# Seven expert rows of each hgrn phase added by VectorE instead of TensorE, and phase 0's side work spread over more slots

### What does this kernel compute?

```python
def peer_ffn(xn, w_q, sub_keys, u_tab, v_tab):
    ...
        q = (xb @ w_q).reshape(PEER_BLOCK, PEER_HEADS, 2, PEER_HALF).astype(jnp.float32)
        s = jnp.einsum('phcd,hckd->phck', q, keys_f)
        sv, si = lax.top_k(s, PEER_TOPK)
        ...
        expert = i1 * PEER_N_KEYS + i2
        gates = jax.nn.softmax(cv, axis=-1)
        u = u_tab[expert]
        act = jax.nn.gelu(jnp.einsum('pd,phkd->phk', xb, u).astype(jnp.float32), approximate=False)
        return jnp.einsum('phk,phkd->pd', (gates * act).astype(xb.dtype), v_tab[expert])
```

### What does the change do?

Three slot tables of phase 0 change: an attention group begins every 23 slots instead of 19, and the projections of two router pairs take 16 and 24 slots instead of 6 each. In phases 1 and 2, seven slots each (59, 61, 72, 74, 76, 79, 81) are vector rows: ScalarE makes the coefficient but no diagonal, TensorE leaves the row out, and VectorE adds coefficient times `v` to `h` one slot later, after the dot product of the next row. The release of a ring slot, and the diagonals' numbering, count the two kinds of rows apart.

```diff
--- before.py
+++ after.py
@@ -42,7 +42,7 @@
 
 HEAD = 8
 ATTN_HEAD = -6
-ATTN_PERIOD = 19
+ATTN_PERIOD = 23
 HGRN_PERIOD = 20
 MIXED = 105
 UNITS = 5
@@ -61,9 +61,9 @@
 
 
 SECOND = Pair(spread((120, 128)), 0, 1, (3, 5) + spread((8, 17)), 13)
-THIRD = (Pair(spread((22, 28)), 28, 29, spread((32, 43)), 39),
+THIRD = (Pair(spread((12, 28)), 28, 29, spread((32, 43)), 39),
          Pair(spread((0, 5), (7, 8)), 10, 11, spread((17, 23), (32, 37)), 33))
-FOURTH = (Pair(spread((41, 47)), 47, 48, spread((52, 63)), 60),
+FOURTH = (Pair(spread((40, 64)), 64, 65, spread((68, 79)), 76),
           Pair(spread((22, 28)), 28, 29, (37, 39, 40, 41, 42, 52, 53, 54, 55, 57, 59), 55))
 HEAD_DVE = {0: tuple(range(111, 118)), 1: tuple(range(118, 125))}
 
@@ -95,6 +95,21 @@
               (1, 0): (1, 2), (1, 1): (0, 2), (1, 2): (1, 3), (1, 3): (0, 3),
               (2, 0): (1, 4), (2, 1): (0, 4), (2, 2): (1, 5), (2, 3): (0, 5),
               (3, 0): (0, 5), (3, 1): (1, 5), (3, 2): (0, 6), (3, 3): (1, 6)}
+
+
+VECTOR_ROWS = ((), (59, 61, 72, 74, 76, 79, 81), (59, 61, 72, 74, 76, 79, 81), ())
+
+
+def vector_row(n):
+    return n % PER in VECTOR_ROWS[n // PER]
+
+
+def vector_rows(n):
+    return sum(vector_row(m) for m in range(n))
+
+
+def tensor_rows(n):
+    return n - vector_rows(n)
 
 
 def heads_at(tile, i):
@@ -243,6 +258,7 @@
         zeros_ready, cleared, warm_ready = sem("zeros_ready"), sem("cleared"), sem("warm_ready")
         half_rows, half_square, half_out = sem("half_rows"), sem("half_square"), sem("half_out")
         dots_ready, diag_ready, slots_free = sem("dots_ready"), sem("diag_ready"), sem("slots_free")
+        coef_ready, v_added = sem("coef_ready"), sem("v_added")
         a_stash = sem("a_stash")
         a_proj, a_v, a_rope, a_qkT_ps, a_qkT = sem("a_proj"), sem("a_v"), sem("a_rope"), sem("a_qkT_ps"), sem("a_qkT")
         a_score, a_nm, a_exp = sem("a_score"), sem("a_nm"), sem("a_exp")
@@ -421,8 +437,10 @@
                     pool.wait_ge(r_done, n // TOPK + 1)
                 if n < RING and k < 6:
                     pool.wait_ge(a_proj, ITERS + ring_groups(k))
-                if n >= RING:
-                    pool.wait_ge(slots_free, n - RING + 1)
+                if n >= RING and vector_row(n - RING):
+                    pool.wait_ge(v_added, vector_rows(n - RING) + 1)
+                elif n >= RING:
+                    pool.wait_ge(slots_free, tensor_rows(n - RING) + 1)
                 pool.indirect_dma_start(
                     out=ring[:, k * 2 * D:(k + 1) * 2 * D], out_offset=None, in_=experts,
                     in_offset=bass.IndirectOffsetOnAxis(ap=idx[:, q:q + 1], axis=0),
@@ -545,10 +563,14 @@
                 link(act.activation(gel[:, k:k + 1], dots[:, k:k + 1], ACT.Gelu))
                 if k == 0:
                     act.wait_ge(r_gate, n // TOPK + 1)
+                if vector_row(n):
+                    copy(coef[:, k:k + 1], gate[:, q:q + 1], scale=gel[:, k:k + 1]).then_inc(coef_ready, 1)
+                    return
                 link(copy(coef[:, k:k + 1], gate[:, q:q + 1], scale=gel[:, k:k + 1]))
-                if n >= DIAGS:
-                    act.wait_ge(slots_free, n - DIAGS + 1)
-                copy(diag[:, n % DIAGS], ident[:], scale=coef[:, k:k + 1]).then_inc(diag_ready, 1)
+                m = tensor_rows(n)
+                if m >= DIAGS:
+                    act.wait_ge(slots_free, m - DIAGS + 1)
+                copy(diag[:, m % DIAGS], ident[:], scale=coef[:, k:k + 1]).then_inc(diag_ready, 1)
 
             def beside(p, q):
                 tile = 1 - own_tile(p)
@@ -643,7 +665,7 @@
             warm_table(2)
             act.wait_ge(half_rows, 1)
             act.activation(mix[:, 0:HALF], acc[:, 0:HALF], ACT.Square, accum_out=ss2[:, 0:1]).then_inc(half_square, 1)
-            act.wait_ge(slots_free, PHASES * PER)
+            act.wait_ge(slots_free, tensor_rows(PHASES * PER))
             act.activation(mix[:, HALF:D], acc[:, HALF:D], ACT.Square, accum_out=ss2[:, 1:2]).then_inc(ss_ready, 1)
             norm_sqrt(norm_at(3, 1), rstd[:])
             act.wait_ge(rstd_ready, norm_at(3, 1) + 1)
@@ -936,11 +958,23 @@
                 dve.wait_ge(slot_in[k], 16 * (n // RING + 1))
                 dve.tensor_tensor_reduce(out=u_rows(k), in0=u_rows(k), in1=xn[:, tile], scale=1.0, scalar=0.0,
                                          op0=ALU.mult, op1=ALU.add, accum_out=dots[:, n % TOPK:n % TOPK + 1]).then_inc(dots_ready, 1)
+                if n and vector_row(n - 1):
+                    add_row(n - 1)
+
+            def add_row(n):
+                tile, k = own_tile(n // PER), slot_of(n)
+                c = n % TOPK
+                dve.wait_ge(coef_ready, vector_rows(n) + 1)
+                if vector_rows(n):
+                    dve.wait_ge(v_added, vector_rows(n))
+                dve.scalar_tensor_tensor(h[:, tile], v_rows(k), coef[:, c:c + 1], h[:, tile], ALU.mult, ALU.add).then_inc(v_added, 1)
 
             def beside(p, q):
                 tile = 1 - own_tile(p)
                 if q == 1 and p:
-                    dve.wait_ge(slots_free, p * PER)
+                    dve.wait_ge(slots_free, tensor_rows(p * PER))
+                    if vector_rows(p * PER):
+                        dve.wait_ge(v_added, vector_rows(p * PER))
                     add_up(tile, acc[:])
                 elif q == 3 and p:
                     norm_ims(norm_at(p, 0))
@@ -1283,8 +1317,10 @@
                         route_project(p * UNITS + unit, c, range(max(first - c * KT, 0), min(end - c * KT, KT)))
 
             def foreground(n):
-                p, k = n // PER, slot_of(n)
-                pe.wait_ge(diag_ready, n + 1)
+                p, k, m = n // PER, slot_of(n), tensor_rows(n)
+                if vector_row(n):
+                    return
+                pe.wait_ge(diag_ready, m + 1)
                 if n % PER == 0 and p:
                     pe.wait_ge(h_ready, evacuations(p))
                 if n == 3 * PER:
@@ -1292,7 +1328,7 @@
                         nc.tensor.matmul(acc[:, j * HALF:(j + 1) * HALF], ident[:], h[:, 1, j * HALF:(j + 1) * HALF],
                                          start=True, stop=True, skip_group_check=True)
                 for j in range(2):
-                    last = nc.tensor.matmul(acc[:, j * HALF:(j + 1) * HALF], diag[:, n % DIAGS], v_rows(k)[:, j * HALF:(j + 1) * HALF],
+                    last = nc.tensor.matmul(acc[:, j * HALF:(j + 1) * HALF], diag[:, m % DIAGS], v_rows(k)[:, j * HALF:(j + 1) * HALF],
                                             start=n % PER == 0 and p < 3, stop=True, skip_group_check=True)
                     if n == PHASES * PER - 1 and j == 0:
                         last.then_inc(half_rows, 1)
```

### What did one profiled run look like?

The page is one execution under the profiler, slowest core; times in us unless marked ns, Lnnn a source line. Parts: engine busy times, 40 slices in busy tenths (PEclk is TensorE's granted clock), DMA queues, the critical chain, the costliest instruction groups (busy, mean ns, idle before and its releaser), DMA issues.

```text
span 1540.8 us, 15954 instructions
## 1 busy us (share of the span) xinstructions
PE 1382.1 (90%) x5002; PEld 751.2 (49%) x5002; DVE 1061.6 (69%) x2557; ACT 666.9 (43%) x1902; POOL 560.3 (36%) x519
## 2 busy tenths in 40 slices
PE   8998989897989898989998999999999979877776
PEld 5663544442555564555455666556455635222222
DVE  3478597754877778676687879867668697764544
ACT  3235354643553344534455335454355444343333
POOL 0034433453333233334543333333353345433431
PEclk9999999999999999999999999999999999999999
DMA  9189999999999999999999999999999999999996
GB/s 369 78 360 415 388 358 389 421 422 421 422 421 423 422 422 422 423 420 390 395 422 425 420 420 410 422 422 421 385 419 422 421 422 421 421 422 421 422 421 264
DMA packets 82996, 616.40 MB, mean 400 GB/s; under 512 B 9760, under 2 KB 10336, under 8 KB 13152
## 3 DMA queue, kind: packets, MB, share of 16 engines
q0 software_dynamic: 73728, 536.90, 84.7%
q1 hardware_dynamic: 8464, 77.97, 12.2%
q10 hardware_dynamic: 720, 0.52, 0.1%
HBM read 614.31 MB, written 1.05 MB: 399 GB/s over the span
## 4 chain that ended last, share of the span: by engine, by line
PE 42%; DMA 30%; DVE 18%; ACT 8%; issue 2%; POOL 0%; DVEq 0%; ACTq 0%
DMA ring<-experts,idx 29%; PE acc L1295 24%; DVE ring L937 8%; PE rbank L1253 4%; PE ab L1185 2%; PE acc L1055 2%; PE ab L1189 2%; ACT diag L436 2%; ACT L545 1%; PE y L1066 1%; ACT coef L436 1%; PE cbank L1253 1%; PE ab L1253 1%; DVE mix L759 1%; DMA ring<-attn_in 1%
## 5 line engine op out<-in xcount | busy, mean ns | idle before, releaser
L1295 PE MATMUL acc<-ring,diag 128*128 128x512 f32 x2048 | 987.5, 610 | 144.2 <-ACT diag L436 142.4
L426 POOL DMA_INDIRECT ring<-experts,idx x512 | 558.8, 1091 | 904.4 <-PE acc L1295 844.6
L937 DVE CUSTOM_DVE_ANT_0 ring<-ring,xn 128x1024 f32<-128x1024 f32 x512 | 624.1, 1223 | 302.2 <-DMA ring<-experts,idx 291.4
L1295 PEld LDWEIGHTS acc<-ring,diag 128*128 128x128 f32 x2048 | 361.2, 191 | 572.3 <-ACT diag L436 284.0
L545 ACT ACTIVATE gel<-dots 128x1 f32<-128x1 f32 x512 | 103.4, 202 | 710.9 <-DVE dots L937 709.6
L436 ACT ACTIVATE diag<-ident,coef 128x128 f32<-128x128 f32 x512 | 205.7, 402 | 19.4 <-PE acc L1295 2.7
L436 ACT ACTIVATE coef<-gate,gel 128x1 f32<-128x1 f32 x512 | 150.9, 295 | 16.6
L1253 PEld LDWEIGHTS rbank<-xTs,wroute 128*128 128x128 f32 x640 | 80.6, 192 | 28.7 <-issue 27.3
L1253 PE MATMUL rbank<-xTs,wroute 128*128 128x128 f32 x640 | 81.1, 275 | 0.9 <-DVE xTs L675 0.9
L1185 PEld LDWEIGHTS ab<-xTs,wmix 128*128 128x128 f32 x512 | 66.1, 194 | 18.7 <-issue 18.7
L1185 PE MATMUL ab<-xTs,wmix 128*128 128x128 f32 x512 | 68.4, 277 | 0.0
(11 more groups left out here) (224 smaller groups left out, 968.7 us busy)
## 6 DMA issues: line engine op xcount, KB each, us to landing
wmix<-hgrn_in SPq DMA_DIRECT2D x14, 2048.0 KB
wroute<-route_w SPq DMA_DIRECT2D x12, 2304.0 KB
ring<-experts,idx POOLq DMA_INDIRECT x512
wmix<-hgrn_out SPq DMA_DIRECT2D x7, 1024.0 KB
ring<-attn_in SPq DMA_DIRECT2D x3, 1536.0 KB, 8.6
wmix<-attn_out SPq DMA_DIRECT2D x4, 1024.0 KB, 11.2
ring<-attn_in SPq DMA_DIRECT2D x2, 768.0 KB, 8.5
h<-x SPq DMA_DIRECT2D x2, 512.0 KB, 6.9
```

Source lines behind the costliest of these rows:

```text
L426: pool.indirect_dma_start(out=ring[:, k * 2 * D:(k + 1) * 2 * D], out_offset=None, in_=experts, in_offset=bass.IndirectOffsetOnAxis(ap=idx ...
L937: dve.tensor_tensor_reduce(out=u_rows(k), in0=u_rows(k), in1=xn[:, tile], scale=1.0, scalar=0.0, op0=ALU.mult, op1=ALU.add, accum_out=dots ...
L1295: last = nc.tensor.matmul(acc[:, j * HALF:(j + 1) * HALF], diag[:, n % DIAGS], v_rows(k)[:, j * HALF:(j + 1) * HALF], start=n % PER == 0 a ...
```

### What were the times without the change?

| what | value |
|---|---|
| time, median of 3 | 1542.29 us (1540.53 to 1544.06) |
| profiled execution, its time / span | 1542.61 us / 1540.8 us |
| TensorE busy | 1382.1 us, 90% |
| VectorE busy | 1061.6 us, 69% |
| ScalarE busy | 666.9 us, 43% |
| read by DMA, mean rate | 616.40 MB, 400 GB/s |
| of that, gathered expert rows | 536.90 MB in 512 gathers |

### What was predicted before the run?

The prediction took the kernel to be bound by the gathers of expert rows, 2.49 us a row at 422 GB/s. From 1542.3 us it took 7 us for phase 0 and 5 us for phases 1 and 2: 1530 us, range 1522 to 1540.

### What happened to the run time?

New time over old: 0.9973, so close to no change.

The changed kernel takes 1538.85 us (median of 20 runs) against 1542.55 us before in the same runs: a ratio of 0.9973 (estimated from all the runs, as every ratio below, so that it is not quite the quotient of the medians), with a 95% interval of 0.9965 to 0.9981, or 2.9 to 5.4 us less. The forecast was 12 us less. The profiled execution took 1537.4 us, with a span of 1535.6 us.

What follows compares the result with a forecast made beforehand.

Steps and rivals of the forecast that it cites:

- the forecast 5 us from phases 1 and 2: Phases 1 and 2: seven vector rows each relieve TensorE just ahead of VectorE's stretch, winning 5 of 9.9 us.
- the first one: Whole kernel: slices under 422 GB/s are all there is to win: 12 us, 5.4 us and 4.5 us in phases 0, 1, 2.
- The stall in the middle of phase 1: Phase 1: slices at 390 and 395 GB/s lack 5.4 us, as TensorE's lag and VectorE's add up.
- The term for phase 0: Phase 0: spread projections and a longer attention period let the ring refill, winning 7 of 12 us.
- a quarter of the old projection in each slot: Phase 0, fourth pair: projection over 24 slots instead of six takes TensorE from 3.06 to under 2.49 us a row.
- The rival forecast: Phases 1 and 2: additions wait for ScalarE's coefficients, carrying 8.5 us more a phase into the levels; 1554 us; slower 0.07.

### Why was the prediction wrong?

- **The direction was right, the size was not.** 12 us were forecast and 4.2 measured (2.9 to 5.4).
- **The main cause: the forecast 5 us from phases 1 and 2 were not won, since the time saved at one stall was lost again at later ones.** With the vector rows alone the kernel took 1543.18 us against 1542.89 before (ratio 1.0003, 0.9994 to 1.0012). The step that failed is the first one, that every slice under 422 GB/s is time to be won on its own. In what follows, the lost time of a stretch is its length less the time that its bytes take at 422.3 GB/s, and the spread is the time from the first to the last of the 16 landings of one gather. The stall in the middle of phase 1 was removed as forecast (5.9 us lost at 440 to 800 us before, 1.2 with the vector rows alone). But across that stall the spread had fallen from 7.9 to 2.3 us. Without it the spread stays at 7.0 us, and is 9.9 us early in phase 2. Ring slots are then held by gathers that wait for the last engine, as I read it, and the next slow stretches stall instead: 4.5 us lost at 900 to 950 us instead of 1.0, and 3.5 us in phase 3 instead of 0.8. In all, the changed kernel lost 9.8 us at 440 to 1500 us, and the kernel with phase 0's new tables and no vector rows 9.3 us.
- **What shows it.** When the engines of the changed kernel were brought together by one added wait in phase 1, the spread early in phase 2 was 3.6 us, the loss at 900 to 950 us fell from 4.4 to 0.1 us, and all of phase 2 lost 1.0 us instead of 5.5. The wait itself cost as much and more (1541.14 us). The half clock described below was gone there as well, so this kernel alone does not separate the two. But among traces with TensorE at full clock at 900 to 950 us, three with a spread of 3.6 to 3.7 us lost at most 0.4 us, the kernel before, with 6.0 us, lost 1.0 us, and three with 7.4 to 8.9 us lost 2.1 to 2.6 us.
- **Part of it is TensorE's clock.** In the changed kernel the granted clock is 0.91 at 900 to 920 us, which holds one of several stretches at 1.2 instead of 2.4 GHz behind waits of TensorE for ScalarE; the kernel before has none there. With these waits filled by products of zeros it is 1.00, and 2.6 of the 4.4 us at 900 to 950 us stay lost. So up to about 2 us of that loss go with the half clock; the spread was smaller there too, 7.4 instead of 9.9 us, which may have its part in it. The whole kernel then took 1537.62 us, not clearly less than 1538.85.
- **The term for phase 0 was somewhat too large.** 7 us were forecast; the new tables alone measured 5.1 us (3.1 to 7.1), so the interval just reaches the forecast. TensorE did fall under the pace of the gathers, but only just: from 3.06 us a row to 2.43 us in the mean over the fourth pair's projection, where a quarter of the old projection in each slot would have given 2.06 us; the trace has attention's pieces in the same rows. What was missed is that the fourth pair's top-k steps, moved 16 slots later, now run into the exponentials of attention's head group 3: 3.7 us are lost at 300 to 440 us, where 0.2 were before. With that pair 8 slots earlier the loss there was 0.3 us, but the kernel took 1537.72 us, no clear gain.
- **The rival forecast did not come.** VectorE's additions, at 1.28 us each, were to slow VectorE's own steps of hgrn. Cut to an eighth of their columns they changed little: 1537.85 us, with an interval that overlaps that of the changed kernel.
- **What stays open.** Why the engines drift apart is shown only in part (last section). In phase 3, spread and half clock are not told apart: every kernel with vector rows has a half-clock stretch between 1180 and 1260 us, and none without them has. That removing the stalls would pay in full if the engines kept together was not tried; phase 2 behind the added wait, with 1.0 us lost, points that way.

### What carries over to other kernels?

In this kernel, whose DMA runs at its full rate nearly all the time, adding up the dips did not give what removing one is worth: the stall also gave slack back to the buffers, and its time returned at the next slow stretches. Before costing a dip in a kernel like it, look at how far apart the 16 landings of one transfer are ahead of it and behind it, and ask how many buffers wait only for the last of them. Work that is moved later in a fixed schedule has to be checked against everything that stands in the new place, table loads of ScalarE among it.

### What did the runs show of the hardware that was not expected?

The landings of one gather of 1.05 MB on the 16 DMA engines, 1 us apart in the first rows, were up to 9.9 us apart in the mean of 8 rows, four times the 2.49 us that a gather takes at 422 GB/s. The Trainium skill, in DMA: Bandwidth & Descriptors, section "Why a DMA increments its semaphore by 16 and not by 1", says that the engines finish independently and that only the full 16 means that all has landed; the traces agree.

Some of the drift comes with instruction fetches. In the quiet part of phase 3 (slots 50 to 126) the last landings of successive gathers come 2.49 us apart. Once or twice in a trace they come 3.37 to 3.46 us apart, six times in four traces (the kernel before, the changed kernel, the new tables alone, and the changed kernel with one wait more), and at least one instruction packet falls into each of those intervals. Most of the other instruction packets there moved no last landing. Each of these traces holds 39 instruction packets of 16 KB, of 1.05 us each in the mean, and some 50 of 8 KB, of 0.34 us. The Trainium skill, in Runtime: NRT & Kernel Launch, section "Instruction fetch mechanics", has each sequencer fetch its program in blocks of 16 KiB over a DMA queue of its own, at a cost that it calls mostly hidden. The 16 KB packets agree with that size, but in these intervals the last landing came about 1 us late. That the fetches make the whole drift is not shown.
